# A decoder step on eight cores: the setup of the S5 tables is reordered and one table moves from GpSimd to TensorE

**Profiler page.** How to read it: one execution, slowest core, us unless ns; L and a number is a source line. 1 busy time by engine, 2 the same in 40 slices (tenths; PEclk the granted TensorE clock), 3 DMA queues, 4 the chain that set the end, 5 groups by cost and what they waited for, 6 DMA issues and landing times.

```text
span 953.7 us, 23913 instructions; the slowest of 8 cores (924.8 to 953.7 us)
## 1 busy us (share of the span) xinstructions
PE 772.9 (81%) x8238; PEld 523.5 (55%) x8238; DVE 604.9 (63%) x1157; ACT 485.8 (51%) x919; POOL 315.3 (33%) x404
## 2 busy tenths in 40 slices
PE   1530748999989988998979899999899889889584
PEld 1320535767565746565656558576657556575431
DVE  4899417663757394757647375848567685867554
ACT  3241517563735554554545365747547564656443
POOL 6867212222212344354212112122122554541220
PEclk9755868999989989989989989999889989999777
DMA  9992943253434526365469653041403365341202
GB/s 183 206 227 43 148 79 62 66 141 86 101 106 68 170 73 187 84 199 136 153 203 164 207 168 106 7 149 24 139 18 139 68 173 115 113 110 42 76 20 91
DMA packets 113286, 110.91 MB, mean 116 GB/s; under 512 B 78512, under 2 KB 87616, under 8 KB 112416
## 3 DMA queue, kind: packets, MB, share of 16 engines
q0 software_dynamic: 10128, 33.28, 18.5%
q10 hardware_dynamic: 16768, 54.83, 16.3%
q1 hardware_dynamic: 86272, 21.27, 10.4%
HBM read 96.57 MB, written 38.77 MB: 142 GB/s over the span
## 4 chain that ended last, share of the span: by engine, by line
PE 55%; DVE 14%; DMA 12%; issue 8%; ACT 4%; POOL 3%; SPq 2%; ACTq 1%; DVEq 1%; POOLq 0%
PE P_bank L372 40%; PE Q_bank L372 13%; DMA U<-scr_u 4%; DVE wout L762 3%; DMA scr_g<-g 2%; DMA y<-xo 2%; DMA xt<-xp 1%; SPq L1109 1%; DMA gF<-scr_g 1%; POOL rs L1694 1%; DVE attG L1394 1%; PE P_bank L415 1%; DVE xo L1511 1%; DVE mixT L762 1%; DVE mixT L1600 1%
## 5 line engine op out<-in xcount | busy, mean ns | idle before, releaser
L372 PE MATMUL P_bank<-hT,win 128*128 128x256 bf16 x2432 | 298.6, 280 | 17.5 <-ACT up L1178 7.1
L372 PEld LDWEIGHTS P_bank<-hT,win 128*128 128x128 bf16 x2432 | 236.9, 100 | 60.9 <-issue 21.1
L372 PE MATMUL P_bank<-wout,mixT 128*128 128x512 bf16 x512 | 129.2, 413 | 7.8 <-DVE mixT L1407 5.2
L372 PE MATMUL P_bank<-win,hT 128*128 128x512 bf16 (+1 forms) x512 | 108.3, 367 | 0.0
L372 PEld LDWEIGHTS P_bank<-wout,mixT 128*128 128x128 bf16 x512 | 51.7, 105 | 78.1 <-issue 32.2
L1694 POOL TENSOR_TENSOR rs<-rs,sz 128x512 f32<-128x512 f32 x48 | 57.8, 1207 | 89.2 <-ACT rs L1317 89.2
L372 PEld LDWEIGHTS P_bank<-win,hT 128*128 128x128 bf16 x512 | 52.7, 107 | 39.5 <-issue 17.3
L1600 DVE SCALAR_TENSOR_TENSOR mixT<-Q_bank,pp,rs 128x256 bf16<-128x256 f32 x96 | 41.5, 478 | 45.4 <-POOL rs L1694 45.4
L1638 POOL CAST SbH<-S 128x192 bf16<-128x192 f32 x48 | 17.9, 374 | 146.4 <-DVE S L1437 146.4
L1377 DVE TENSOR_TENSOR hT<-P_bank,pp 128x1024 bf16<-128x1024 bf16 x32 | 39.1, 1223 | 36.6 <-PE P_bank L415 36.2
L415 PE MATMUL P_bank<-kb_sb,xs 128*128 128x128 bf16 x256 | 21.4, 231 | 47.6 <-DVE kg L1527 25.8
(11 more groups left out here) (299 smaller groups left out, 1579.4 us busy)
## 6 DMA issues: line engine op xcount, KB each, us to landing
xo<-xp ACTq DMA_DIRECT2D x16, 512.0 KB, 6.2
y<-xo ACTq DMA_DIRECT2D x16, 512.0 KB, 6.5
xt<-y ACTq DMA_DIRECT2D x16, 512.0 KB, 5.4
xt<-xp ACTq DMA_DIRECT2D x14, 512.0 KB, 5.0
xo<-y ACTq DMA_DIRECT2D x14, 512.0 KB, 5.8
yp<-xo ACTq DMA_DIRECT2D x14, 512.0 KB, 2.8
win<-w_in POOLq DMA_DIRECT2D x9, 512.0 KB, 14.7
win<-wb_in ACTq DMA_DIRECT2D x9, 512.0 KB, 6.2
```

Source lines behind the costliest of these rows:

```text
L372: return pe.matmul(out, lhsT=lhsT, rhs=rhs, start=start, stop=stop, skip_group_check=True)
```

**Old kernel.**

| what | before |
|---|---|
| time, median of 3 runs (lowest to highest) | 961.09 us (957.73 to 975.01) |
| profiled execution, its own time | 954.72 us |
| its span, slowest core | 953.7 us |
| spans of the eight cores | 924.8 to 953.7 us |
| PE busy | 772.9 us (81%) |
| DVE / ACT / POOL busy | 604.9 / 485.8 / 315.3 us |
| PE busy in 0 to 100 us, by tenths of it | 0.0, 1.4, 7.9, 3.3, 2.9, 3.6, 4.4, 2.5, 0.0, 1.7 us |
| PE busy in 200 to 300 us | 93.1 us |

**Computes.**

```python
h = rmsnorm(x, norm_g)
p = jnp.einsum('btd,de->bte', h, w_in)             # all projections; uc is S5's input, here u
...
# s5_ssm, per channel group: 16 groups of 16 channels, 64 complex states
ab_re, ab_im = mag * jnp.cos(li * dt), mag * jnp.sin(li * dt)
bb_re = co_re[..., None] * Br - co_im[..., None] * Bi
bb_im = co_re[..., None] * Bi + co_im[..., None] * Br
bu_re = jnp.einsum('gpc,btgc->btgp', bb_re, u)
bu_im = jnp.einsum('gpc,btgc->btgp', bb_im, u)
...                                                # scan over time gives x_re, x_im
y = (einsum('gcp,btgp->btgc', C_re, x_re) - einsum('gcp,btgp->btgc', C_im, x_im)
     + D.reshape(C_GROUPS, C_GROUP) * u)
...
out = jnp.einsum('bte,ed->btd', mix, w_out);  return x + out
```

**Change tried.**

- The second table `tC2` is no longer computed on GpSimd (24 products and subtractions of 128x512). It is one matmul of `tC` with a constant 128x128 matrix per four groups, four per layer, evicted by ScalarE.
- SyncE issues `u` of block 0 before the tables' stores and loads.
- DVE makes only layer 1's `tB` and `tC` before the loop. Layer 0's `tB` comes at the end of iteration 0; layer 0's `tC`, `tC2` and taps come in iteration 1.
- GpSimd issues the loads of three groups of `w_in` (uc, fa, fq), then computes the rotations' angles, then issues the other eight groups. The wait for x ahead of fa's load is gone.
- The load of `w_out` and the conversions of layer 1's weights come an iteration later, and the load of `xo` for block 0 comes after the taps of layer 0.

```diff
@@ new functions
+        def pe_tC2(l):
+            for j in range(4):
+                pe.wait_ge(*Q.before("tC2", (l, j)))
+                mm(Q.bank("tC2", (l, j))[:, :], kb[:, 128:256], tC[:, 4 * j:4 * j + 4, 1:9, :].rearrange("p g d c -> p (g d c)"),
+                   True, True).then_inc(Q.full, 1)
+        def act_C2(l):
+            if l == 0:
+                act.wait_ge(sm["out_C2"], 16)
+            for j in range(4):
+                act.wait_ge(*Q.filled("tC2", (l, j)))
+                act.activation(out=tC2[:, 4 * j:4 * j + 4, :, :].rearrange("p g d c -> p (g d c)"), in_=Q.bank("tC2", (l, j))[:, :],
+                               func=AF.Copy).then_inc(Q.done("tC2", (l, j)), 1)
@@ pe_S5V, pe_y
             if a == 0:
+                pe.wait_ge(*Q.emptied("tB", (0, 7)))
...
             if a == 0:
                 pe.wait_ge(sm["tT_in"], 16 * 16)
+                pe.wait_ge(*Q.emptied("tC2", (0, 3)))
@@ begin, tables_rot
-            for n, a, e in WGROUPS:
-                if n == "fa":
-                    for t in range(2):
-                        pool.wait_ge(sm["x_in%d" % t], 16)
+        def begin_w(groups):
+            for n, a, e in groups:
                 pool.dma_start(out=win[:, a:e, :, :].rearrange("p u k c -> p u (k c)"),
...
                 pool.tensor_scalar(out=ANG[l], in0=ANG[l], scalar1=math.pi, scalar2=-math.pi, op0=ALU.min, op1=ALU.max).then_inc(tr, 1)
+            begin_w(WGROUPS[3:])
+            begin_wgl()
@@ ahead of the loop
         begin()
+        begin_w(WGROUPS[:3])
         act.preload_act_table_set("natural_log_exp_and_others")
         tables_begin()
         tables_rot()
         tables_B(1)
         tables_C(1)
-        tables_C2(1)
-        tables_B(0)
-        tables_end(1)
-        tables_C(0)
...
-        sp_T(1)
@@ in the loop: ScalarE
-            if it == 0:
-                act_xo(0)
...
-                act_tables(1)
+                act_tB(1)
...
+            if it == 0:
+                act_K(1)
...
+            if it == 0:
+                act_C2(1)
+            if it == 1:
+                act_K(0)
+                act_C2(0)
+                act_s_x(0)
...
-            if it == 0:
-                act_tables(0)
...
+            if it == 0:
+                act_tB(0)
@@ in the loop: VectorE
+            if it == 1:
+                tables_C(0)
...
+            if it == 0:
+                tables_end(1)
...
+            if it == 1:
+                tables_end(0)
...
             if it == 0:
-                tables_end(0)
+                tables_B(0)
@@ in the loop: GpSimd
-            if it == 0:
-                tables_C2(0)
-                pool_wout()
-            if it == 0:
-                pool_weights(0)
...
+            if it == 1:
+                pool_s_x(0)
+                pool_wout()
+            if it == 2:
+                pool_weights(0)
@@ in the loop: TensorE
             if it == 0:
-                pe_tables(1)
+                pe_tB(1)
...
+            if it <= 1:
+                pe_tK(1 - it)
+                pe_tC2(1 - it)
...
-            if it == 0:
-                pe_tables(0)
...
+            if it == 0:
+                pe_tB(0)
@@ in the loop: SyncE
             if inb:
                 sp_u(b)
-            if it == 0:
-                sp_T(0)
+            if it <= 1:
+                sp_T(1 - it)
```

More of the change, by code:

```diff
@@ L243, in pm @@
             return ap.unsqueeze(1).broadcast_to([sh[0], n] + sh[1:])
-        names = ["kload", "prm0", "prm1", "big0", "big1", "kf", "tmag", "tsin", "tab2", "trot", "kcopy", "w2load", "wgload", "gfload", "tab", "out_r", "out_C", "out_C2", "out_B", "out_T", "tabinB", "tabinC", "tT_in", "tzero",
+        names = ["kload", "prm0", "prm1", "big0", "big1", "kf", "tmag", "tsin", "trot", "kcopy", "w2load", "wgload", "gfload", "tab", "out_r", "out_C", "out_C2", "out_B", "out_T", "tabinB", "tabinC", "tT_in", "tzero",
                  "w0_rb", "w1_rb", "w0_out", "w1_out", "wcast", "wocast", "x_in0", "x_in1", "xo_in0", "xo_in1", "y_out0", "y_out1", "state_out",
@@ L261, in build, with plan_tB, plan_tK @@
         cnt = {"tab": 0}
-        for l in (1, 0):
+        def plan_tB(l):
             for j in range(8):
                 Q.plan("tB", (l, j))
-            for j in range(4):
-                Q.plan("tK", (l, j))
+        def plan_tK(l):
+            for kind in ("tK", "tC2"):
+                for j in range(4):
+                    Q.plan(kind, (l, j))
+        plan_tB(1)
+        plan_tK(1)
+        plan_tB(0)
         def at(it, k):
@@ L326, in build @@
                 P.plan("qkB", b)
+            if it == 1:
+                plan_tK(0)
             for k in (5, 6, 7):
@@ L386, in pe_project, with pe_tB @@
             ins.then_inc(P.full, 1)
-        def pe_tables(l):
+        def pe_tB(l):
             pe.wait_ge(sm["tab"], cnt[("PB", l)])
@@ L398, in pe_tables, with pe_tK @@
                 ins.then_inc(Q.full, 1)
+        def pe_tK(l):
             pe.wait_ge(sm["tab"], cnt[("C9", l)])
@@ L407, in pe_tables @@
                 ins.then_inc(Q.full, 1)
+        def pe_tC2(l):
+            for j in range(4):
+                pe.wait_ge(*Q.before("tC2", (l, j)))
+                mm(Q.bank("tC2", (l, j))[:, :], kb[:, 128:256], tC[:, 4 * j:4 * j + 4, 1:9, :].rearrange("p g d c -> p g (d c)"),
+                   True, True).then_inc(Q.full, 1)
         def pe_hT(x, t):
@@ L489, in pe_S5V @@
         def pe_S5V(a):
+            if a == 0:
+                pe.wait_ge(*Q.emptied("tB", (0, 7)))
             if a == 8:
@@ L855, in tables_begin @@
             cnt["small"] = cnt["tab"]
[L857 to L894, removed]
@@ L945, in tables_C @@
                 dve.wait_ge(sm["out_C"], 16)
+                dve.wait_ge(*Q.filled("tC2", (1, 3)))
             ts(tC[:, :, 0, :], CA, sgn, -1.0, ALU.mult, ALU.mult)
@@ L952, in tables_C, with act_tB @@
             cnt[("C9", l)] = cnt["tab"]
[L954 to L974, removed]
+        KTS = [xof[0:16, 0:1024].bitcast(BF16), kts]
+        KD = [s3(xof[:, 1024:1280]), s3(ahf[:, 0:256])]
+        def act_tB(l):
             if l == 0:
@@ L980, in act_tables, with act_K @@
                                func=AF.Copy).then_inc(Q.done("tB", (l, j)), 1)
+        def act_K(l):
             if l == 0:
-                act.wait_ge(sm["tT_in"], 16 * 8)
+                act.wait_ge(sm["out_r"], 16)
             for j in range(4):
@@ L985, in act_tables @@
                 ps = Q.bank("tK", (l, j))[0:16, :].rearrange("p (g k) -> p g k", g=4)
-                kk = kts[:, j * 512:(j + 1) * 512].rearrange("p (g k) -> p g k", g=4)
+                kk = KTS[l][:, j * 512:(j + 1) * 512].rearrange("p (g k) -> p g k", g=4)
                 act.activation(out=kk[:, :, 16:128], in_=ps[:, :, 16:128], func=AF.Copy).then_inc(sm["kcopy"], 1)
+        def act_C2(l):
+            if l == 0:
+                act.wait_ge(sm["out_C2"], 16)
+            for j in range(4):
+                act.wait_ge(*Q.filled("tC2", (l, j)))
+                act.activation(out=tC2[:, 4 * j:4 * j + 4, :, :].rearrange("p g d c -> p (g d c)"), in_=Q.bank("tC2", (l, j))[:, :],
+                               func=AF.Copy).then_inc(Q.done("tC2", (l, j)), 1)
         def tables_end(l):
-            t1 = s3(ahf[:, 0:256])
+            t1 = KD[l]
+            if l == 0:
+                dve.wait_ge(sm["out_r"], 16)
             tt(t1[0:16], pm(kb[0:16, 0:16], 16), pf(prm(l, "D")[0:16], 16), ALU.mult)
@@ L1005, in sp_T @@
                 sp.dma_start(out=tb_r, in_=ROT[1]).then_inc(sm["out_r"], 16)
+                sp.wait_ge(*Q.emptied("tB", (1, 7)))
+                sp.dma_start(out=tb_B, in_=flat(tB)).then_inc(sm["out_B"], 16)
                 sp.wait_ge(sm["tab"], cnt[("C9", 1)])
                 sp.dma_start(out=tb_C, in_=flat(tC)).then_inc(sm["out_C"], 16)
[L1008 to L1011, removed]
             sp.wait_ge(*Q.emptied("tK", (l, 3)))
@@ L1019, in sp_T @@
                 sp.dma_start(out=tT[i * 16:(i + 1) * 16, :, j * 16:128],
-                             in_=kts.rearrange("p (g k) -> p g k", g=16)[:, :, 0:128 - 16 * j]).then_inc(sm["tT_in"], 16)
+                             in_=KTS[l].rearrange("p (g k) -> p g k", g=16)[:, :, 0:128 - 16 * j]).then_inc(sm["tT_in"], 16)
             if l == 1:
+                sp.wait_ge(*Q.emptied("tC2", (1, 3)))
+                sp.dma_start(out=tb_C2, in_=flat(tC2)).then_inc(sm["out_C2"], 16)
                 sp.wait_ge(sm["tT_in"], 16 * 8)
@@ L1049, in begin, with begin_wgl, tables_rot @@
                     pool.memset(flat(zca), 0.0).then_inc(sm["s_zero"], 1)
+        def begin_wgl():
             pool.dma_start(out=wgl[:, :, :, :].rearrange("p l k c -> p l (k c)"), in_=w_gl.rearrange("l p k -> p l k")).then_inc(sm["wgload"], 16)
+        def tables_rot():
+            tr = sm["trot"]
+            pool.wait_ge(sm["tab"], cnt["ang"])
+            for l in (1, 0):
```

(63 more changed lines are left out.)

**Effect.** Run time went down by 0.64%.

The changed kernel takes 952.77 us (median of 20 runs), the kernel before 959.98 us (median of 20). The ratio is 0.9936, 95% interval 0.9916 to 0.9955: faster, by 0.6%, clearly measured and within 2%. The forecast was 931 us. A kernel's time here is the median of all its runs, and its ratio and interval rest on the runs alone in which no die had a lower granted clock (the changed kernel's 20th run took 986.32 us with 0.80 on four cores).

The account below looks back on a forecast made before the run. The prediction took TensorE to bound the steady part, but a DVE, SyncE and U-reload chain the first 133 us. Mixers 40 us earlier, less 10 us given back, net 30 us: from 961 to 931 us, range 916 to 946.

Parts of the forecast that it names:

- U leaves the path, and DVE then sets the begin: Start, before block 0's mixers: U there by about 80 us, DVE sets their begin at 93 us instead of 133.5, gaining 40.
- U's reload: Start: u stored 53 us earlier, so U may again take 37 us beside the weights' loads and land by about 80.
- DVE's tables of layer 1: Start: without GpSimd's tC2 beside them, products take 1.28 us instead of 1.95; twelve save 8 us, ending at about 57.
- The 5 us added for the later weights: Start: v's weight group, which needed 31 us to land, is issued some 12 us later; 5 us added to the mixers' begin.
- Given back: 10 us in iteration 1: Iteration 1: layer 0's tC on DVE, with taps and their reload ahead of the first y, costs 10 us in all.
- The 9 us of DVE for layer 0's tC: Iteration 1: computing layer 0's tC there costs about 9 us of DVE, part of the 10 us given back.
- tables on TensorE and ScalarE: The rest of the change's cost, the tables' work moved to these engines: claimed small, no size given.
- strongest way to the other side: Late weights and U's packets share saturated queues, landing at 120 us; iteration 1's tables stall TensorE 20 us more: about 968 us.

**Why the prediction was wrong.**

The forecast was a gain of 40 us at the begin of block 0's mixers, 10 us given back, 931 us in all. Measured: 952.8 us, and so the range of 916 to 946 us was missed. The direction was right.

**U leaves the path, and DVE then sets the begin: right, and undersized.** The forecast had the mixers begin at 93 us instead of 133.5. They begin at 83.5 us on the slowest cores (83.8 against 128.3 us in the mean over the cores), directly behind DVE's tB of layer 0 (end 78.2 us) and its matmuls and evictions. U's reload, feared at 37 us beside the weights' loads, needed 19.3 us and less per transfer, and DVE's products without GpSimd beside them took 1.28 us, as forecast. DVE's tables of layer 1 were forecast to end at 57 us instead of 65 and ended at 51.0: the products took 9 us less, and they also began 5 us earlier (34.7 against 40.1 us), which the forecast did not have. The 5 us added for the later weights were not needed; their largest group landed in 25.4 us. With one step of this alone, u stored and reloaded ahead of the tables in the kernel before, the mixers began at 118.1 us in the mean and the kernel took 946.0 us.

**"Given back: 10 us in iteration 1" was too small.** Iteration 1 (from block 0's matmuls of U with tB to block 1's) grew by 17.9 us, from 40.6 to 58.5. The 9 us of DVE for layer 0's tC were sized about right: it takes 8.2 us on DVE, and moved to the end of iteration 0 it took 7.2 us off iteration 1. What was missing is an order: tC2's matmuls stand ahead of the mixers' outputs on TensorE and need PSUM banks that DVE frees behind its scans, a wait of 6.8 us.

**The step that failed is the sum itself, which ended at iteration 1.** It called the rest, "tables on TensorE and ScalarE", small, and did not price the move of GpSimd's conversions of layer 1's weights (transfers from DRAM to DRAM, in five portions of 1280 KB). The changed kernel has two of the five portions in iteration 2 and one in iteration 5, where the kernel before had one and none. They cost 11.8 and 12.0 us there, 23.8 us in all, about as much as the whole shortfall: 952.8 less 931 is 22 us. (The 7.9 us more in iteration 1 are largely made up by the 4.5 us more at the begin and 1.9 us in other iterations.) The mechanism is in the chain: the store of y took 24.7 us behind two portions (5.7 us before), the store of a sample state 13.7 us behind the fifth (4.8 us and less before, on the slowest core), and ScalarE's and GpSimd's orders pass such a wait on to TensorE.

**The main cause of the measured outcome** is therefore: some 45 us were won at the begin, and 42 us given back in three iterations, 24 of them by transfers queued beside moved conversions. It is shown by moving the conversions alone. With the first two portions issued at the start of iteration 1, where the DMA engines had been idle from 80 to 110 us (share 0.06), and none in iteration 5, iterations 2 and 5 fell from 64.5 and 65.8 to 54.4 and 52.1 us, the store of y to 6.6 us, and the kernel took 934.5 us instead of 952.8, a ratio to before of 0.9761 (0.9725 to 0.9797). That the place counts and not the amount is shown by the third place tried: behind w_out's load, beside the writing of layer 0's taps, the same portions lengthened iteration 1 from 58.5 to 80.2 us, and the kernel took 950.6 us. The Trainium skill says in "DMA: Bandwidth & Descriptors", section "Queues, rings and completion order", that each DMA engine goes round between the queues that have work for it, a packet at a time. The traces agree: beside the conversions ScalarE's queue got 92 packets through while GpSimd's got 83 (176 to 192 us of the changed kernel), and with the conversions beside the taps SyncE's got 357 through while GpSimd's got 355 (127 to 149 us), 0.02 MB against 2.89 MB.

**The forecast's strongest way to the other side** was that late weights and U's small packets clog the queues until 120 us, for 968 us. It was the right kind of cause at the wrong place: the queues were clogged in iterations 2 and 5, and by the conversions.

What stays open: the 6.8 us of TensorE behind the taps' end were not tried by themselves. Of the three kernels with layer 0's tC at the end of iteration 0, two end where the taps' transfers, not DVE, limit iteration 1, and the third, with the conversions left in place, loses 4.3 of its 7.2 us in iterations 2 and 5, so the worth of a better order of iteration 1 alone can't be read from them. The time is that of the slowest core of eight, and the marks are of one profiled execution each; the 4.7 us left in their mean and the 7.2 us of the medians are not expected to agree more closely.

**What to carry to other kernels.**

When work is moved from the start of a pipelined kernel into its loop, each bulk transfer that moves with it must be priced in the iteration where it lands: list what waits for a transfer in that iteration (here a store of y, a sample state, small table reloads) before anything else. Time every iteration by one mark in both traces; a large gain that vanishes then shows as single long iterations, each with a chain of its own to read. Count packets, too, and not only bytes, of a small transfer that the chain waits for. And try the smallest part alone: u ahead of the tables in SyncE's order, one line moved, was worth 14 us, twice as much as the whole.

**What the runs showed of the hardware.**

- Small transfers suffer more from bulk ones than their size suggests. Eight taps' transfers of 8 to 64 KB needed 2.6 to 6.2 us in one stretch and 8.6 to 35.8 us beside w_out's load and two portions of conversions; the store of u, 128 KB, took 25.8 us beside two portions (23.5 to 29.2 us over the eight cores) and 2.0 us in quiet. The queues shared the engines by packets and not by bytes, nearly one for one where the engines were full (slowest cores): 112 packets of SyncE's to 112 of GpSimd's in 16 us, 357 to 355 in 22 us, with about 0.06 MB to 1.84 and 0.02 to 2.89 MB.
- Issuing can stall too. One of SyncE's eight issues of the taps held its queue for 22.7 us, another for 4.5 us, where the first five took 0.6 to 0.9 us, while the DMA engines were busy. With tC early as well, the longest one took 24.9 us.
- The arrival of U differed between cores of the same execution before the change: iteration 1 began at 115.7 to 135.1 us, with u stored behind the tables and reloaded beside GpSimd's bulk loads. With u first it began at 116.6 to 120.1 us, with the whole change at 83.5 to 84.1 us.
